# A decoder step: the first five units multiply raw tokens, and the normalization is applied behind them

## The edit

The tokens are transposed raw, once, and split into r_hi and r_lo; these are the operands of the first five units (iq and ik). The norm's gain goes into the weights of these units: ScalarE and VectorE apply it chunk by chunk for units 0 and 1, GpSimd for units 2, 3 and 4. The factor of each token (one over the root of its mean square) is worked out later, spread over all partitions by products with diagonal matrices, and multiplied into the results of the five units when VectorE copies them out. The normalized operand h_hi, h_lo for the units from q on is made from x by VectorE and ScalarE, one chunk of features after the other. The first unit's weights are loaded ahead of the last token block, the first unit runs its first 272 tokens and then the others, and TensorE runs some products of constants at the start. GpSimd sums r_hi and r_lo to x for three blocks and the sample tokens; VectorE copies the fourth. The index pages are turned after the fifth unit. The core of the diff:

```diff
-        return (kind, j, [("w_in", 0, DC, W_AT[kind] + P * j, cols, "h", 0)])
+        operand = "r" if kind in ("iq", "ik") else "h"
+        return (kind, j, [("w_in", 0, DC, W_AT[kind] + P * j, cols, operand, 0)])
...
-    jobs = [("h", TT, 0), ("h", TT, 1)] + [("h", t, k) for t in range(TT) for k in range(2)]
-    jobs += [("x", t, k) for t in range(TT) for k in range(2)] + ["xs", "prm"]
+    jobs = [("h", TT - 1, k) for k in range(2)]
+    jobs += ["prm"]
...
-    xtok = place("xtok", [P, TT + 1, D], F32, "act_hi")
-    lines = place("lines", [NH, LW], F32, "act_hi", 22656)
+    xtok = place("xtok", [P, TT + 1, D], F32, "h_hi")
+    r_hi = place("r_hi", [P, DC, T], F32R, "qT")
+    r_lo = place("r_lo", [P, DC, T], F32R, "act_hi", 8704)
+    gain8 = place("gain8", [DC, P], F32, "tail")
+    gainT = place("gainT", [P, DC])
+    junk = place("junk", [P, D], F32, "iqT")
+    diag = place("diag", [P, TT + 1, P], F32, "iqT", 4096)
...
+        raw_jobs = [(0, 0), (0, 1), (TT, 0), (1, 0), (1, 1), (2, 0), (2, 1), (3, 0), (3, 1)]
+        raw_bank = {(0, 0): psX[0], (0, 1): psX[1], (TT, 0): psD[:, 0, :], (1, 0): psD[:, 2, :], (1, 1): psD[:, 3, :],
+                    (2, 0): held[:, 0, :], (2, 1): held[:, 1, :],
+                    (3, 0): bank(("h", 3, 0)), (3, 1): bank(("h", 3, 1))}
...
-            sp.dma_start(prm[R_MIX:R_MIX + 1, :], a["norm_mix"]).then_inc(gain_in, 16)
+            sp.dma_start(gain8[:], a["norm_mix"][0].rearrange("(c p) -> c p", p=P)).then_inc(gain_in, 16)
             sp.dma_start(xtok[0:NS, TT, :], a["x_sample"].rearrange("b j d -> (b j) d")).then_inc(x_in[TT], 16)
             for t in range(TT):
+                if t == TT - 1:
+                    load(0)
                 sp.dma_start(xtok[:, t, :], a["x_prompt"][0, P * t:P * (t + 1), :]).then_inc(x_in[t], 16)
-            load(0)
             load(1)
...
-            job_read(sp, ("x", TT - 1, 1))
-            job_read(sp, "xs")
+                    load(RING + 2)
+            job_read(sp, ("h", TT - 1, 0))
+            job_read(sp, ("h", TT - 1, 1))
+            sp.wait_ge(x_ok_p, TT)
             sp.dma_start(x_d, x[:].rearrange("p c t -> p (c t)")).then_inc(x_saved, 16)
...
+            def raw_hi(t, k):
+                if t < TT - 1 or t == TT:
+                    act.wait_ge(raw_up, raw_jobs.index((t, k)) + 1)
+                else:
+                    got_job(act, ("h", t, k))
+                dst, src = turned(t, k, r_hi)
+                sc.copy(dst, src).then_inc(r_hi_ok, 1)
...
+            def gained_hi(n, c):
+                act.wait_ge(w_loaded[n], 16)
+                sc.activation(whi[:, n, c, :], wraw[:, n, c, :], ACT.Copy, scale=gainT[:, c:c + 1]).then_inc(gw_hi, 1)
...
+            def normal_hi(c):
+                act.wait_ge(hn_ok, c + 1)
+                sc.copy(h_hi[:, c, :], hmul[c % 2][:]).then_inc(hn_hi, 1)
...
             start_square(0)
+            for t, k in raw_jobs[:-2]:
+                raw_hi(t, k)
+            act.wait_ge(gain_ok, 1)
+            for c in range(DC):
+                gained_hi(0, c)
+            raw_hi(TT - 1, 0)
+            raw_hi(TT - 1, 1)
+            for c in range(DC):
+                gained_hi(1, c)
             start_square(1)
             start_square(2)
             start_square(3)
             round_weights(2)
+            start_root()
             round_weights(3)
...
+            normal_hi(0)
+            normal_hi(1)
+            decay_start()
+            normal_hi(2)
+            normal_hi(3)
+            round_weights(RING)
+            normal_hi(4)
+            normal_hi(5)
+            round_weights(RING + 1)
+            normal_hi(6)
+            normal_hi(7)
+            round_weights(RING + 2)
+            round_weights(RING + 3)
...
+            dve.wait_ge(gain_col, 1)
+            v.tensor_copy(gainT[:], psD[:, 2, 0:DC]).then_inc(gain_ok, 1)
+            def raw_lo(t, k):
+                dve.wait_ge(r_hi_ok, raw_jobs.index((t, k)) + 1)
+                dst, src = turned(t, k, r_lo)
+                hi, _ = turned(t, k, r_hi)
+                v.tensor_tensor(dst, src, hi.bitcast(F32), ALU.subtract).then_inc(r_ok, 1)
+            def raw_copy(k):
+                dst, src = turned(TT - 1, k, x)
+                ins = v.tensor_copy(dst, src)
+                read_job(ins, ("h", TT - 1, k))
+            def gained_lo(n, c):
+                dve.wait_ge(gw_hi, DC * n + c + 1)
+                ins = v.scalar_tensor_tensor(wlo[:, n, c, :], wraw[:, n, c, :], gainT[:, c:c + 1],
+                                             whi[:, n, c, :].bitcast(F32), ALU.mult, ALU.subtract)
+                if c == DC - 1:
+                    ins.then_inc(w_lo, 1)
+                elif n == 0:
+                    ins.then_inc(w_first, 1)
+            def scaled_queries(j):
+                t = NTH[("iq", j, False)]
+                got_tile(dve, t)
+                read_tile(v.tensor_tensor(two(iqT[:, j, :]), two(rb[:]), acc(t), ALU.mult), t)
+            def normal_rows(c):
+                if c >= 2:
+                    dve.wait_ge(hn_hi, c - 1)
+                    dve.wait_ge(hn_lo, c - 1)
+                v.scalar_tensor_tensor(two(hmul[c % 2][:]), two(x[:, c, :]), gainT[:, c:c + 1], held[:, :, 0:HT],
+                                       ALU.mult, ALU.mult).then_inc(hn_ok, 1)
+            def normal_lo(c):
+                dve.wait_ge(hn_hi, c + 1)
+                v.tensor_tensor(h_lo[:, c, :], hmul[c % 2][:], h_hi[:, c, :].bitcast(F32), ALU.subtract)\
+                    .then_inc(hn_lo, 1)
+            for t, k in raw_jobs[:-2]:
+                raw_lo(t, k)
+            dve.wait_ge(gain_ok, 1)
+            for c in range(DC - 2):
+                gained_lo(0, c)
+            raw_lo(TT - 1, 0)
+            for c in range(DC - 2, DC):
+                gained_lo(0, c)
+            raw_lo(TT - 1, 1)
+            for c in range(DC):
+                gained_lo(1, c)
+            raw_copy(0)
+            raw_copy(1)
+            dve.wait_ge(s_sq, TT + 1)
+            means = stat[:, 8:8 + TT + 1]
+            inverse_mean(means, stat[:, 0:TT + 1]).then_inc(s_mean, 1)
+            dve.wait_ge(s_root, 1)
+            for t in range(TT + 1):
                 rows = P if t < TT else NS
+                v.tensor_scalar(diag[0:rows, t, 0:rows], ident[0:rows, 0:rows], stat[0:rows, 16 + t:17 + t], None,
+                                ALU.mult).then_inc(s_diag, 1)
+            dve.wait_ge(s_rb, 1)
+            link(v.tensor_copy(two(rb[:]), held[:, :, 0:HT]))
+            scaled_queries(0)
+            job_read(dve, ("h", TT - 1, 0))
+            job_read(dve, ("h", TT - 1, 1))
+            dve.wait_ge(x_ok_p, TT)
+            normal_rows(0)
+            normal_rows(1)
+            normal_lo(0)
+            scaled_queries(1)
+            for c in range(2, DC):
+                normal_rows(c)
+                normal_lo(c - 1)
+                if c == 4:
+                    scaled_queries(2)
+            normal_lo(DC - 1)
+            scaled_queries(3)
+            kw = HD + NH
+            t = FIRST_TILE["ik"]
+            got_tile(dve, t)
+            v.tensor_tensor(two(ikw[0:kw, :]), two(rb[0:kw, :]), acc(t)[0:kw], ALU.mult).then_inc(ik_ok, 1)
...
+            def gained_weights(n):
+                cc = UNITS[n][2][4]
+                pool.wait_ge(w_loaded[n % RING], 16 * (n // RING + 1))
+                w = wraw[:, n % RING, :, 0:cc]
+                g_.tensor_tensor(w, w, gain_rows(cc), ALU.mult).then_inc(w_gain, 1)
+            def raw_sum(t):
+                pool.wait_ge(r_ok, raw_jobs.index((t, 1 if t < TT else 0)) + 1)
+                c0, c1 = columns(t)
+                g_.tensor_tensor(x[:, :, c0:c1], r_hi[:, :, c0:c1].bitcast(F32), r_lo[:, :, c0:c1].bitcast(F32),
+                                 ALU.add).then_inc(x_ok_p, 1)
...
+            raw_sum(0)
+            raw_sum(TT)
+            raw_sum(1)
+            raw_sum(2)
+            gained_weights(2)
+            gained_weights(3)
+            pool.wait_ge(w_lo, 2)
+            lower_weights(2)
+            lower_weights(3)
+            gained_weights(RING)
+            lower_weights(RING)
...
                 if n == 0:
                     if c % 4 == 0:
-                        job_read(pe, ("h", TT - 1, c // 4))
-                    if c < 6:
-                        pe.wait_ge(w_first, c // 2 + 1)
+                        pe.wait_ge(r_ok, raw_jobs.index((TT - 1 if second else TT - 2, c // 4)) + 1)
+                    if second:
+                        pass
+                    elif c < DC - 1:
+                        pe.wait_ge(w_first, c + 1)
                     else:
                         pe.wait_ge(w_lo, 1)
+                elif n == U["q"]:
+                    pe.wait_ge(hn_lo, c + 1)
...
+            def raw_turn(t, k):
+                rows = P if t < TT else NS
+                if k == 0:
+                    pe.wait_ge(x_in[t], 16)
+                if t == 1 and k == 0:
```

(182 more changed lines are left out.)

24 lines of the change are left out of this document (1 added, 23 removed).

## The program it belongs to

```python
def _rmsnorm(x, g):
    xf = x.astype(jnp.float32)
    y = xf * lax.rsqrt(jnp.mean(xf * xf, axis=-1, keepdims=True) + EPS)
    return (y * g.astype(jnp.float32)).astype(x.dtype)

h = _rmsnorm(x, norm_mix)
z = h @ w_in
xr, gr, q, k, v, iq, ik, iw, ga, gb = jnp.split(z, _split_points(), axis=-1)
```

## Where the time went without the edit

| | |
|---|---|
| time, median of 3 runs | 1033.09 us (1032.38 to 1033.3) |
| span of the profiled execution | 1030.5 us |
| TensorE matmul busy | 1005.6 us, 98% of the span |
| VectorE busy | 498.5 us, 48% |
| ScalarE busy | 421.1 us, 41% |
| GpSimd busy | 443.8 us, 43% |
| chain that ended last | TensorE 92%, VectorE 2%, DMA 2%, ScalarE 2% |

### Its profile

How to read it: one execution, slowest core, us unless ns; L and a number is a source line. 1 busy time by engine, 2 the same in 40 slices (tenths; PEclk the granted TensorE clock), 3 DMA queues, 4 the chain that set the end, 5 groups by cost and what they waited for, 6 DMA issues and landing times.

```text
span 1030.5 us, 19288 instructions
## 1 busy us (share of the span) xinstructions
PE 1005.6 (98%) x7845; PEld 960.3 (93%) x7845; DVE 498.5 (48%) x780; ACT 421.1 (41%) x715; POOL 443.8 (43%) x301
## 2 busy tenths in 40 slices
PE   6999999999999999999999999999999999999997
PEld 4986998789999899899999999999999999999997
DVE  5126899588995335423554343333001333334475
ACT  5324233688985343333334322232122223233545
POOL 2423441176787445434532543333444333334440
PEclk9999999999999999999999999999999999999999
DMA  6633365542231344033262422322233232132502
GB/s 189 199 53 82 99 188 174 157 143 63 82 102 39 93 103 103 22 97 91 62 188 84 138 87 83 100 62 77 80 111 102 85 100 66 52 89 60 151 15 88
DMA packets 168751, 101.98 MB, mean 99 GB/s; under 512 B 12626, under 2 KB 160754, under 8 KB 168418
## 3 DMA queue, kind: packets, MB, share of 16 engines
q1 hardware_dynamic: 168674, 100.91, 34.6%
HBM read 93.26 MB, written 7.63 MB: 98 GB/s over the span
## 4 chain that ended last, share of the span: by engine, by line
PE 92%; DVE 2%; DMA 2%; ACT 2%; issue 1%; SPq 0%; POOL 0%; DVEq 0%; ACTq 0%; POOLq 0%
PE psD L1942 81%; PE psX L1890 2%; PE psX L2137 1%; PE psX L2206 1%; PE held L2230 1%; PE held L1890 1%; PE psD L2334 1%; PE psX L2024 1%; DMA x<-x_saved 1%; DMA wraw<-in_w_in 0%; DVE xn L1179 0%; DMA xtok<-in_x_prompt 0%; PE held L2094 0%; PE held L2151 0%; DMA ptok<-in_p_sample 0%
## 5 line engine op out<-in xcount | busy, mean ns | idle before, releaser
L1734 POOL TENSOR_TENSOR wlo<-wraw,whi 128x1024 fp32r<-128x1024 f32 (+4 forms) x216 | 387.9, 1808 | 509.8 <-ACT whi L636 504.7
L1942 PE MATMUL psD<-h_hi,whi 128*128 128x272 f32 (+1 forms) x1584 | 337.3, 294 | 0.6 <-POOL wlo L1734 0.5
L1942 PE MATMUL psD<-h_hi,wlo 128*128 128x272 f32 (+1 forms) x1584 | 328.9, 289 | 0.0
L1942 PE MATMUL psD<-h_lo,whi 128*128 128x272 f32 (+1 forms) x1584 | 328.3, 289 | 0.0
L1942 PEld LDWEIGHTS psD<-h_hi,whi 128*128 128x128 f32 (+1 forms) x1584 | 249.9, 189 | 12.1 <-issue 9.1
L636 ACT CAST whi<-wraw 128x1024 fp32r<-128x1024 f32 (+4 forms) x165 | 154.9, 939 | 239.6 <-PE psD L1942 220.6
L1942 PEld LDWEIGHTS psD<-h_lo,whi 128*128 128x128 f32 (+1 forms) x1584 | 249.7, 189 | 0.0
L1942 PEld LDWEIGHTS psD<-h_hi,wlo 128*128 128x128 f32 (+1 forms) x1584 | 248.5, 189 | 0.0
L1942 PE MATMUL psD<-act_hi,whi 128*128 128x272 f32 x672 | 140.6, 290 | 0.9 <-DVE act_lo L1499 0.5
L1942 PE MATMUL psD<-act_hi,wlo 128*128 128x272 f32 x672 | 139.1, 288 | 0.0
L1942 PE MATMUL psD<-act_lo,whi 128*128 128x272 f32 x672 | 138.6, 288 | 0.0
(11 more groups left out here) (282 smaller groups left out, 1003.8 us busy)
## 6 DMA issues: line engine op xcount, KB each, us to landing
wraw<-in_w_in SPq DMA_DIRECT2D x48, 512.0 KB, 4.5
wraw<-in_w_ffn_gate SPq DMA_DIRECT2D x22, 512.0 KB, 3.8
wraw<-in_w_ffn_up SPq DMA_DIRECT2D x22, 512.0 KB, 3.8
wraw<-in_w_ffn_down SPq DMA_DIRECT2D x16, 384.0 KB, 3.3
wraw<-in_w_ffn_down SPq DMA_DIRECT2D x16, 320.0 KB, 3.2
kpg<-in_cache_k SPq DMA_DIRECT2D x16, 256.0 KB, 3.0
wraw<-in_w_rnn_out SPq DMA_DIRECT2D x8, 512.0 KB, 4.5
wraw<-in_w_o SPq DMA_DIRECT2D x8, 512.0 KB, 6.2
```

The lines of the kernel that those rows point to most:

```text
L1734: ins = g_.tensor_tensor(wlo[:, s, r0:r1, 0:cc], wraw[:, s, r0:r1, 0:cc], whi[:, s, r0:r1, 0:cc].bitcast(F32), ALU.subtract)
L1942: ins = te.matmul(psD[0:cc, b0 + half, 0:HT], w[:, s, c, 0:cc], m[:, k0 + c, HT * half:HT * (half + 1)], start=(part == 0 and c == 0 and w ...
```

## Expected

The prediction took TensorE, preceded by the start, as the chain of waits up to about 55.6 us. Gains of 14 and 4 us, less 3 to 8 lost at the sixth unit, left about 12: 1021 us, range 1014 to 1028.

## Timing with the edit

Run time went up by 0.68%.

| | before | after |
|---|---|---|
| time, median of 7 runs | 1032.8 us (1030.99 to 1033.3) | 1039.6 us (1036.06 to 1042.62) |
| span of the profiled execution | 1030.5 us | 1039.5 us |
| TensorE matmul busy | 1005.6 us | 1006.9 us |
| VectorE busy | 498.5 us | 526.1 us |
| mean granted clock of TensorE | 0.998 | 0.983 |

The kernel after is slower by 0.7%: the ratio is 1.0068, with a 95% interval from 1.0055 to 1.0081. The forecast was 1021 us.

The account below looks back on a forecast made before the run.

Parts of the forecast that it names:

- the turns behind the fifth unit: Index pages' turns, in the chain from 55.6 to 60.1 us, move behind the fifth unit, cost nothing beside the following wait: 4 us gained.
- The lead: About 14 us gained by the fourth unit's end, 4 us more from the moved index-page turns: 18 us before losses.
- a first unit held back by its chunks: At the first unit, waiting for weight chunks that get the gain applied: a cost of 1 to 2 us.
- the products with them: TensorE's products with the diagonal matrices that spread the token factors: a cost estimated at 1 us.
- slow products: The first 72 products cost 1.98 us over the later rate; TensorE kept at work from the start saves about 2 us.
- The wait that was forecast: Sixth unit waits for VectorE's eight normalizations and subtractions until 50 to 55 us; TensorE could be there at 47: 3 to 8 lost.
- The rival named for a slower time: VectorE and GpSimd slow each other, the sixth unit waits until about 70 us, time 1037 us; chance of slower 0.07.
- the first product came earlier: At the start, tokens turned raw and only once: the first product, before at 22.58 us, moves 10 us earlier.
- the sum: 18 us gained, less 3 to 8 us lost to the sixth unit's wait: about 12 us left, giving 1021 us.

## Looking back

### Why the prediction was wrong

**The main cause: a copy moved in front of the weights.** The change turns the index pages and works out the bias lines (two small products) behind the fifth unit instead of ahead of it. So the copy of the bias lines to DRAM, 640 KB, is issued at 69.06 us instead of 60.96, and the weights of unit 9, which ScalarE has to round before it can go on with the index scores, are queued 7.0 us behind it instead of 13.5. They land 11.01 us after their issue instead of 5.02, and TensorE stands for 9.8 us at one place, where before it waited 0.7 at most. Behind that wait its granted clock is 0.50 from 88 to 92 us, which costs about 1.7 us more. So the kernel took 1039.6 us, against 1032.8 before and the 1021 forecast. This is shown from two sides. With three units' weights issued ahead of that copy, and nothing else changed, the kernel after took 1026.8 us instead of 1039.6. With the two small products put back ahead of the fifth unit it took 1026.68 us, and the load 4.52 us. Sending only the outputs of the index keys behind the weights left it at 1036.64 us, with a wait of 8.0 us. The kernel before gains only 2.8 us by the same reordering of the queue (1029.16 us).

The step of the prediction that failed here is the sentence that the turns behind the fifth unit cost nothing there and give 4 us. It counted what moved on TensorE and not the transfer that starts when the moved product is done. Of the stretch from 55.6 to 60.1 us that it gave to the turns, 1.05 us is ScalarE rounding weights and 0.96 these two products. Nor did the moved work cost nothing on TensorE: the wait that was to hide it did not come, and in the chain of the kernel after the turns take 0.87 us twice and the products of the bias lines 1.17, inside the sixth unit. On the DMA view of the kernel after, from 68 to 84 us in 40 slices (the busy share of the DMA engines in tenths, and what they moved), the copy is plain to see: about 51 GB/s, slice after slice, until the weights get through:

```profile
DMA  0000003446944444444445444444444446899955
GB/s 0 0 0 0 0 0 51 51 51 85 181 52 51 51 51 51 51 51 51 51 51 62 51 51 51 51 51 51 51 51 51 51 51 79 152 177 225 193 115 116
```

At 51 GB/s the 640 KB take 12.8 us, so that a load issued 7.0 us behind it finds it still at work, and one issued 13.5 us behind does not. The Trainium skill's page "DMA: Bandwidth & Descriptors" says (Why a DMA increments its semaphore by 16 and not by 1) that a transfer uses the largest number of engines, up to 16, that divides the outermost dimensions (those of size 1 left out) of both its sides. That would be 8 for this copy, whose outermost dimension is 8, and the trace agrees: the mean busy share of the 16 engines is 4 to 5 tenths while it runs alone.

**The lead was not 18 us but 2 to 6.** The prediction had the fourth unit's end 14 us earlier and what comes behind the fifth unit, where the index keys are turned, 18 us earlier, less 3 to 8 that VectorE takes back. In the profiled execution the index keys were turned at 69.42 us against 71.38 before; in another execution of the same code up to there, at 65.30. The missing part has these pieces:

- The weight remainders of the first unit. The prediction allowed 1 to 2 us for a first unit held back by its chunks. VectorE's six remainders took 9.15 us, up to 2.46 us each, while GpSimd summed the raw tokens and put the gain into the next weights; TensorE waited 6.0 us for them. The same operation took 0.27 us each (eight in 2.19 us) where GpSimd stood still. With GpSimd's sums held back the six took 1.66 us.
- The diagonal matrices. The prediction has the products with them (estimated 1 us, measured 2.32), but not VectorE's five operations that make them: 6.22 us beside GpSimd's subtractions, 1.01 us without. TensorE waited 4.3 us.
- The clock of TensorE. The prediction gave back 2 us of slow products, as TensorE would be kept at work. It was not. It stood for 3.9 us just before its first product, and the granted clock from 15 to 24 us was 0.51 (0.5 is the 1.2 GHz level, against 2.4 GHz). It stood again from 32.3 to 36.6 us, and in the stretches from 36.6 us on the granted clock was 0.68, 0.50 and 0.52, up to 48 us. The 144 products of the third to fifth unit took 20.34 us; with the weights issued ahead of the copy, in an execution with the granted clock at 1.00 from 41 us, they took 18.18. (Before, the granted clock reads 1.00 over the slow first products too, so that what slowed them there is not shown.) The executions of the kernel after differ along with it: the fastest, 1036.06 us, had a mean granted clock of 0.988, the slowest, 1042.62 us, one of 0.982.

Both collisions are of one kind: an operation of VectorE with its operands in SBUF, beside one of GpSimd there. The Trainium skill's page "SBUF — State Buffer" (SBUF: two separate sides) says that the two engines share a port pair, which one operation locks for its whole length; of VectorE's operations it names those with two inputs in SBUF and those in a mode that uses both ports. The trace agrees: 0.27 us became up to 2.46, about the length of one of GpSimd's operations (2.37 us for the sum of a token block). Keeping GpSimd apart from these operations alone gave 1035.38 us instead of 1039.6, although its sums then met the next eight remainders, which took 12.06 us instead of 2.19 and held TensorE for 8.8. Together with the weights issued ahead of the copy the time was 1022.89 us.

**The wait that was forecast did not come.** The prediction took 3 to 8 us off for eight normalizations on VectorE ahead of the sixth unit, at 2.3 us for each subtraction. They took 1.28 us each in the mean, and TensorE, itself late, never waited for them. The price was misread: the prediction put the 2.3 us down to the operands' place in SBUF, against 0.69 with one in PSUM. But the 14 subtractions of 2.3 us in the trace before each began about 0.6 us into one of GpSimd's and ended behind it, as here (start us, us):

```profile
604.03 2.39 POOL L1734 TENSOR_TENSOR wlo<-wraw,whi 128x1024 fp32r<-128x1024 f32 x1 [2.31 <-ACT whi L636]
604.70 2.30 DVE L1596 TENSOR_TENSOR act_lo<-hmul,act_hi 128x544 f32 x1 [0.91 <-ACT act_hi L977]
```

In the kernel after, one that met nothing took 0.72 us, and two beside GpSimd took 4.88 together:

```profile
52.69 0.72 DVE L1238 TENSOR_TENSOR h_lo<-hmul,h_hi 128x544 fp32r<-128x544 f32 x1
...
55.73 4.88 DVE L1238 TENSOR_TENSOR h_lo<-hmul,h_hi 128x544 fp32r<-128x544 f32 x2
...
57.53 5.34 POOL L1812 TENSOR_TENSOR wlo<-wraw,whi 128x1024 fp32r<-128x1024 f32 x2 [0.34 <-ACT whi L660]
```

So the place of the operands alone costs next to nothing here; what runs on GpSimd beside it does. The rival named for a slower time, VectorE and GpSimd slowing each other until the sixth unit waits to 70 us, had the collision right and its place wrong: it struck the first unit and the diagonals, and the sixth unit began at 63.9 us. That its time, 1037 us, lies near the one measured is luck: most of the loss came from the copy.

What was right: the first product came earlier, by 7.8 us (14.8 us against 22.58) where 10 were forecast. With the queue alone out of its way, a gain of the change's own is not shown: with the same reordering of the queue in both, the kernel after stands at 0.9957 (0.9941 to 0.9972) and the kernel before at 0.9973 (0.9960 to 0.9985) of the kernel before, and these intervals overlap. With GpSimd kept apart as well, the kernel after stands at 0.9905 (0.9889 to 0.9922), clear of both. That 1022.89 us lies in the range forecast, 1014 to 1028, does not bear out the sum: the second unit still waits 8.8 us there.

### What to carry to other kernels

When a step is moved, follow what it starts as well as what it costs: a small product can release a long copy, and here the weights next in the queue waited for it. Measure how long the copies in a queue really take, and put the loads that are needed soon ahead of them. And before work is shared out to GpSimd, look at which of VectorE's operations will run at the same time with all operands in SBUF: an operation of 0.27 us on the way to TensorE can become one of 2.46. A price read from a trace holds for what ran beside it: the 2.3 us of a subtraction were 0.72 where GpSimd stood still.

### What the hardware showed that was not expected

A copy from 8 partitions, 640 KB, ran at 51 GB/s, while the loads of weights over 128 partitions moved 287 to 345 GB/s in the kernel before. A load of 512 KB queued behind it landed 11.01 us, in another run 14.34 us, after its issue; with the copy done it took 4.52 and, in the kernel before, 5.02 us. The issuing instruction shows it too: 4.69 us for an output of 8 KB whose issue took 1.36 us with the copy done.
